# First block's attention: scores from high and low halves in fp32r, head by head

## The chip, the cores and the metric

The kernel runs on one core of one Trainium2 chip. The metric is the time of one execution in device microseconds; several executions are timed and their median is given. The engines named here are TensorE (PE, and PEld for its weight loads), VectorE (DVE), ScalarE (ACT), GpSimd (POOL) and SyncE (SP), which only issues transfers.

## What is computed

The reference runs two transformer models one behind the other on 512 tokens of width 1024. The first (two layers) mixes three things in each layer: a Fourier mix, an attention, and a gated linear recurrence, and then a gated feed-forward part. The change concerns its attention alone: 8 query heads of 64 features on 2 key/value heads, over 256 context keys and 512 token keys. Layer 0 also computes the attention of the 256 context tokens among themselves; layer 1 does not.

```python
def attend(q, k, v):
    s = jnp.einsum('bkgqd,bksd->bkgqs', q, k).astype(jnp.float32) * (HEAD_DIM ** -0.5)
    p = jax.nn.softmax(s, axis=-1).astype(v.dtype)
    return jnp.einsum('bkgqs,bksd->bkgqd', p, v)

def attention_group(ux, uc, base_c, q_gain, k_gain, tabs, ctx_out):
    qx = group_q(apply_axial_rope(q_heads(col(ux, OFF_Q, ATT_W), q_gain), tabs))
    kx = apply_axial_rope(kv_heads(col(ux, OFF_K, ATT_KV_W), k_gain), tabs)
    ...
    k_all = jnp.concatenate([kc, kx], axis=2)
    v_all = jnp.concatenate([vc, vx], axis=2)
    out_x = ungroup(attend_blocked(qx, k_all, v_all))
```

All inputs are float32.

## The kernel before

Every engine has a program of its own, written out by hand; each runs its instructions strictly in order, and they meet through counting semaphores, one per engine (T for PE, A for ACT, V for DVE, G for POOL). A wait names an event, for example `(name, "S", g)`, which stands for the count that the semaphore has after it.

The attention of a layer is a loop of `te_attend`, `ac_attend` and `ve_attend` over tiles `g`. There are four pairs of heads `c` (the two heads `h` of a pair share one key head, `c // 2`), and for each pair a list of tiles of 128 queries: in layer 1 four tiles with 768 keys each, in layer 0 these four and two context tiles with 256 keys each. That makes 16 and 24 tiles.

For one tile PE makes the scores of both heads (L1408): fp32 matmuls whose weights are the 64 x 128 queries of one head and whose moving side are 512 and then 256 keys. Head 0 lies on rows 0 to 63 and head 1 on rows 64 to 127, so the array's two halves are used by turns; the keys stand in `KK` twice, the second time with the halves exchanged (two ACT copies of 64 rows, L1799). Scores go to banks 0 and 1 for head 0, 2 and 3 for head 1. One semaphore count behind the last matmul tells of both heads.

DVE takes the maximum of each head's row (L1534) and scales it (L1536); ACT takes the exponential (L1482) into `PB`, with the row sums. PE turns `PB` block by block (L1422, six 128 x 128 transposes for 768 keys) into banks 4 and 5; ACT copies bank 4 to `PT` (L1492), DVE bank 5 (L1545). PE multiplies the values by `PT` (L1442), two matmuls a block, and spreads the inverse sums (L1446); DVE writes the result (L1557). The order on PE within tile `g` is: turn of head 0, scores of tile `g + 1`, turn of head 1, values of tile `g - 1`. On DVE: copy of head 0, result of tile `g - 2`, maxima of both heads of tile `g + 1`, copy of head 1, reciprocal. On ACT: copy of head 0, inverses, copy of head 1, both exponentials of tile `g + 1`. Banks 4 and 5 are shared by both heads and by all tiles, so every turn waits for the copies of the turn before it.

```python
            for g in range(4 * n):
                if between:
                    between(g, 0)
                turn(g, 0)
                if g + 1 < 4 * n:
                    scores(g + 1)
                if between:
                    between(g, 1)
                turn(g, 1)
                if g:
                    values(g - 1)
```

Ahead of the loop stands the Fourier part (`te_fourier` and its companions), whose last matmuls on PE are L1718; then come the scores of the first tile, then the Fourier part's last product (`te_mixed`, L1757), then the loop. Queries are rotated by POOL pair by pair (`rotated_queries`), from sines that DVE makes one pair ahead (L1583). Behind the attention comes the recurrence, for which SP fetches weight pieces of 512 KB into free space (L550) while the attention runs.

## Time and profile before

| what | value |
|---|---|
| median of 3 runs | 3615.97 us (3609.8 to 3627.21) |
| the profiled execution's own time | 3623.38 us |
| its span, first to last instruction | 3622.1 us |
| PE busy | 3505.3 us, 97% of the span |
| DVE, ACT, POOL busy | 2446.0, 1510.7, 253.8 us |
| attention of layer 0 | 222.8 to 342.0 us |
| attention of layer 1 | 1166.4 to 1259.4 us |

Times within the trace count from the start of the span. A row of order of time has the start, the duration, the engine, the line and what is written from what; "x6" means six instructions of that line in a row, merged, and a bracket at the end gives how long the engine had waited and which instruction released it. For PE, a row's duration runs to the end of the last matmul, which overlaps the start of the next; the distance from one start to the next is what the work costs on PE. An fp32 matmul shows as two records.

### The profile page before, as it was taken

Reading aid. Unit: us, or ns where it says so; the run is one execution under the profiler, and the core shown is the slowest. Engines: PE = TensorE matmul, PEld = TensorE weight load, DVE = VectorE, ACT = ScalarE, POOL = GpSimd, SP = SyncE. Lnnn points to the kernel's source line nnn. Section 1 sums busy time; section 2 is a strip of 40 time slices with the busy share of each in tenths; the row PEclk is TensorE's granted clock in tenths of the full one; section 3 lists DMA queues with packets and bytes.
Section 4 is the critical chain, followed back from the end, with each engine's and each line's share of the span. In section 5 each row is a group of like instructions: output and inputs, shape, how many; then the busy total and the mean of one; then the engine's idle time right before and its main releaser. Section 6 shows DMA issues by size and latency. Waiting matters only on the chain.

```text
span 3622.1 us, 56685 instructions
## 1 busy us (share of the span) xinstructions
PE 3505.3 (97%) x23020; PEld 3089.4 (85%) x23020; DVE 2446.0 (68%) x3781; ACT 1510.7 (42%) x2468; POOL 253.8 (7%) x278
## 2 busy tenths in 40 slices
PE   9998999999999899999999998999999999999998
PEld 6866889999977677899989986789998999888997
DVE  6956766565664666577677776677677767567767
ACT  3245353342432634345434544534354435234434
POOL 1031300000002130000010002010001000011000
PEclk9999899999999989999999999999999999999999
DMA  6611012212243122233223322122232233322222
GB/s 275 246 37 41 13 59 88 88 59 85 79 144 98 59 69 92 93 115 107 105 70 117 105 98 84 59 82 90 103 116 89 88 105 115 113 70 92 90 101 92
DMA packets 83139, 346.90 MB, mean 96 GB/s; under 512 B 11153, under 2 KB 13329, under 8 KB 52929
## 3 DMA queue, kind: packets, MB, share of 16 engines
q1 hardware_dynamic: 68400, 290.62, 23.0%
q0 software_dynamic: 12176, 50.55, 4.1%
q8 instruction: 185, 3.03, 0.4%
q10 hardware_dynamic: 2304, 2.10, 0.2%
q14 instruction: 74, 0.60, 0.1%
HBM read 337.46 MB, written 2.10 MB: 94 GB/s over the span
## 4 chain that ended last, share of the span: by engine, by line
PE 77%; DVE 9%; ACT 4%; issue 3%; DMA 1%; POOL 1%; DVEq 0%; ACTq 0%; POOLq 0%
PE PS L2536 26%; PE PS L620 19%; PE PS L587 19%; PE PS L589 3%; PE PS L1408 2%; DVE WL L564 2%; PE PS L2388 2%; ACT WH L559 2%; DVE nmax_a L1534 2%; PE PS L1422 1%; PE PS L931 1%; DMA raw<-in_panels 1%; PE PS L1442 1%; PE PS L2004 1%; PE PS L2390 1%
## 5 line engine op out<-in xcount | busy, mean ns | idle before, releaser
L564 DVE TENSOR_TENSOR WL<-raw,WH 128x2048 fp32r<-128x2048 f32 x176 | 409.1, 2328 | 181.1 <-ACT WH L559 180.9
L559 ACT ACTIVATE WH<-raw 128x2048 fp32r<-128x2048 f32 x176 | 335.0, 1908 | 286.5 <-PE PS L587 157.5
L2701 DVE TENSOR_TENSOR SL<-raw,SH 128x512 fp32r<-128x512 f32 x264 | 180.2, 687 | 55.0 <-ACT SH L2616 44.0
L2536 PE MATMUL PS<-XH_ff,SH 128*128 128x384 f32 (+1 forms) x512 | 159.6, 312 | 0.0
L620 PE MATMUL PS<-XHq,WH 128*128 128x512 f32 (+1 forms) x448 | 157.1, 351 | 2.6 <-DVE XLq L3095 2.6
L2536 PE MATMUL PS<-XL_ff,SH 128*128 128x384 f32 (+1 forms) x512 | 159.6, 312 | 0.0
L2536 PE MATMUL PS<-XH_ff,SL 128*128 128x384 f32 (+1 forms) x512 | 159.6, 312 | 0.0
L620 PE MATMUL PS<-XHq,WL 128*128 128x512 f32 (+1 forms) x448 | 154.0, 344 | 0.0
L620 PE MATMUL PS<-XLq,WH 128*128 128x512 f32 (+1 forms) x448 | 153.9, 343 | 0.0
L2591 ACT ACTIVATE SH<-raw 128x1024 fp32r<-128x1024 f32 x88 | 92.5, 1051 | 116.0 <-PE PS L587 81.1
L2363 DVE SCALAR_TENSOR_TENSOR X<-PS,mod,X 128x512 f32<-128x512 f32 x104 | 63.4, 643 | 107.7 <-PE PS L589 56.7
L2536 PE MATMUL PS<-XH_b,SH 128*128 128x256 f32 x448 | 127.0, 283 | 0.4 <-ACT SQ L2643 0.4
L2536 PE MATMUL PS<-XH_a,SH 128*128 128x256 f32 x448 | 126.9, 283 | 0.0
L2536 PE MATMUL PS<-XL_a,SH 128*128 128x256 f32 x448 | 126.8, 283 | 0.0
L2536 PE MATMUL PS<-XL_b,SH 128*128 128x256 f32 x448 | 126.8, 283 | 0.0
L2536 PE MATMUL PS<-XH_a,SL 128*128 128x256 f32 x448 | 126.8, 283 | 0.0
L2536 PE MATMUL PS<-XH_b,SL 128*128 128x256 f32 x448 | 126.7, 283 | 0.0
L620 PE MATMUL PS<-XH_b,WH 128*128 128x256 f32 (+1 forms) x352 | 117.6, 334 | 2.6 <-DVE XL_b L3095 2.6
L587 PE MATMUL PS<-HH_ff,WH 128*128 128x512 f32 x304 | 119.1, 392 | 0.9 <-DVE X L2363 0.9
L620 PE MATMUL PS<-XH_a,WH 128*128 128x256 f32 (+1 forms) x352 | 117.7, 334 | 2.1 <-DVE XL_a L3095 2.1
L587 PE MATMUL PS<-HH_ff,WL 128*128 128x512 f32 x304 | 118.9, 391 | 0.0
L587 PE MATMUL PS<-HL_ff,WH 128*128 128x512 f32 x304 | 118.7, 390 | 0.0
(633 smaller groups left out, 11463.8 us busy)
## 6 DMA issues: line engine op xcount, KB each, us to landing
raw<-in_panels SPq DMA_DIRECT2D x202, 1024.0 KB, 4.8
raw<-in_panels SPq DMA_DIRECT2D x248, 256.0 KB, 3.3
ada_win<-in_ada_panels POOLq DMA_DIRECT2D x24, 1024.0 KB, 5.1
piece<-in_ada_panels SPq DMA_DIRECT2D x20, 512.0 KB, 5.9
row<-in_ada_panels POOLq DMA_DIRECT2D x16, 512.0 KB, 5.7
ada_start<-in_ada_panels POOLq DMA_DIRECT2D x6, 1024.0 KB, 13.0
X<-in_xT SPq DMA_DIRECT2D x4, 768.0 KB, 8.0
FX<-in_dft_x POOLq DMA_DIRECT2D x2, 1024.0 KB, 5.8
```

Of the source, the lines that this page charges most:

```text
L559: H.up(ac.activation(WH[s].rearrange("p k n -> p (k n)"), raw[:, n % 2, :], ACT.Copy), n)
L564: L.up(ve.tensor_tensor(WL[s].rearrange("p k n -> p (k n)"), raw[:, n % 2, :], WH[s].bitcast(F32).rearrange("p k n -> p (k n)"), ALU.subtr ...
L587: t = te.matmul(PS[:, j, :], lhsT, x[:, k, 0:SEQ], start=st, stop=end)
L589: t = te.matmul(PS[:, 2 + j, 0:CTX], lhsT, x[:, k, SEQ:TOK], start=st, stop=end)
L620: t = te.matmul(PS[:, to, cols], w[s][:, k, j * P:(j + 1) * P], x(k)[:, cols], start=k == first and q == 0, stop=k == last and q == 2)
L1408: m = te.matmul(PS[:, 2 * h + a // BANK, 0:min(BANK, nk - a)], Q(c, h, q0), K(c, h, k0 + a, min(BANK, nk - a)), start=True, stop=True)
L1534: V.up(ve.tensor_reduce(b["nmax"][h][:], S, AX_X, ALU.max))
L2363: t = ve.scalar_tensor_tensor(X[:, m, a:b], PS[:, 2 * q + j, 0:b - a], mod[:, l, m + g_col, q:q + 1], X[:, m, a:b], ALU.mult, ALU.add)
L2388: t = te.matmul(PS[:, to, :], w[s][:, k, cut], b[x][k][:, 0:SEQ], start=st, stop=end)
L2536: mm = te.matmul(PS[:, banks[f](i), 0:half], w[:, op(up, q), k * P:(k + 1) * P], b[x][t][:, k, :], start=first and k == 0 and r == 0, stop ...
L2591: A.up(ac.activation(SH_[:, op(up, 4):op(up, 4) + 2, :].rearrange("p q n -> p (q n)"), quarter(n, 0, 2), ACT.Copy), (up, "A1 high", i))
L2701: return ve.tensor_tensor(SL_[:, op(up, q), :], src, SH_[:, op(up, q), :].bitcast(F32), ALU.subtract)
```

## The change

The scores of the first block's attention become products of the type fp32r, which is faster to multiply but keeps fewer bits. To keep the precision, queries and keys are split into a high half (the value rounded to fp32r) and a low half (what is left). For each head the weights are a stack on 128 rows, `QS`: the high queries on the 64 rows of the pair's key head (`side`), the low queries on the other 64. The moving side `KS` has the high keys on both halves, so one product over 128 rows gives high x high + low x high. A second one over 64 rows, with the low keys `KL`, adds high x low into the same bank. Low x low is left out.

The high halves are made by ACT: four copies of 64 rows for the keys in place of two, and three copies for each pair of heads (`ac_split_queries`; the third is a helper, `TQ`, on the rows where the low half is computed). The low halves are subtractions by DVE: two for the keys, two for each pair (`ve_low_queries`). For the first pair this stands ahead of the loop; for the pair `c + 1` ACT's copies stand behind the exponentials at the end of the second tile of pair `c`, and DVE's subtractions at the end of its third tile.

Each head's scores are issued apart and have a count of their own: PE does turn of head 0, scores of head 0, turn of head 1, scores of head 1, values. DVE's maximum of head 1 moves behind the copy of head 1. The query stacks lie in space into which SP fetched pieces; SP now waits for the scores of the third pair before the first pieces, and in layer 1 for all scores before the fourth piece. The attention of the second model (`te_moba`) uses the same functions with its old products and its old order.

```diff
--- before.py
+++ after.py
@@ -317,7 +317,8 @@
-        b["KK"] = [shelf.take(f"KK{side}_{l}", [P, TOK]) for side in range(2)]
+        b["KK"] = shelf.take(f"KK_{l}", [P, TOK])
+        b["KL"] = shelf.take(f"KL_{l}", [P, TOK], F32R)
...
@@ -331,13 +332,20 @@
+        b["TQ"] = nc.alloc_sbuf_tensor_at(f"TQ_{l}", [P, TOK], F32R, offset=stats + 4 * TOK)
...
+        b["KS"] = [shelf.take(f"KS{side}_{l}", [P, TOK], F32R) for side in range(2)]
+        b["QS"] = [split_queries(Shelf(stats + 2 * 4 * TOK), 0), split_queries(Shelf(free if l == 0 else dft_at.at), 1)]
...
@@ -543,8 +551,12 @@
             sp.wait_ge(*G[(f"at{l}", 3, "QR")])
+            sp.wait_ge(*T[(f"at{l}", "S", 3 * len(attention1_tiles(l)) - 1, 1)])
+            sp.wait_ge(*V[(f"at{l}", 3, "low queries")])
             for q in range(2 * sum(HG_STEPS[l])):
                 s, h = q % len(pieces), q % 2
+                if l and q == 3:
+                    sp.wait_ge(*T[(f"at{l}", "S", 4 * len(attention1_tiles(l)) - 1, 1)])
...
@@ -1405,11 +1417,25 @@
+            def head_scores(g, h):
+                c, t = divmod(g, n)
+                q0, k0, nk, dm = tiles[t]
+                if t == 0 and h == 0:
+                    te.wait_ge(*queries_ready(c))
+                for k in (2 * h, 2 * h + 1):
+                    wait_bank(k)
+                for a in range(0, nk, BANK):
+                    w = min(BANK, nk - a)
+                    m = products(c, h, q0, k0 + a, w, PS[:, 2 * h + a // BANK, 0:w])
+                T.up(m, (name, "S", g, h))
+                for k in (2 * h, 2 * h + 1):
+                    bank(k, A, name, "exp", g, h)
...
@@ -1456,10 +1486,15 @@
                 turn(g, 0)
                 if g + 1 < 4 * n:
-                    scores(g + 1)
+                    if apart:
+                        head_scores(g + 1, 0)
+                    else:
+                        scores(g + 1)
...
                 turn(g, 1)
+                if apart and g + 1 < 4 * n:
+                    head_scores(g + 1, 1)
                 if g:
                     values(g - 1)
...
@@ -1566,8 +1601,11 @@
                 if g + 1 < 4 * n:
                     maxima(g + 1, 0)
+                    if not apart:
+                        maxima(g + 1, 1)
+                turn(g, 1)
+                if apart and g + 1 < 4 * n:
                     maxima(g + 1, 1)
-                turn(g, 1)
                 inverse(g)
...
@@ -1582,6 +1620,33 @@
+        def ac_split_queries(l, c):
+
+            b, name, n, side = mix1[l], f"at{l}", TOK if l == 0 else SEQ, c // 2
+            ac.wait_ge(*G[(name, c, "QR")])
+            if c == 1:
+                ac.wait_ge(*T[(name, "S", 0, 1)])
+            if c >= 2:
+                ac.wait_ge(*T[(name, "S", (c - 1) * len(attention1_tiles(l)) - 1, 1)])
+            if c:
+                ac.wait_ge(*V[(name, c - 1, "low queries")])
+            for h in (side, 1 - side):
+                A.up(ac.activation(b["QS"][c % 2][h][rows(side), :], queries_of(l, c, h), ACT.Copy))
+            A.up(ac.activation(b["TQ"][rows(1 - side), 0:n], queries_of(l, c, 1 - side), ACT.Copy), (name, c, "high queries"))
+
+        def ve_low_queries(l, c):
+
+            b, name, n, side = mix1[l], f"at{l}", TOK if l == 0 else SEQ, c // 2
+            ve.wait_ge(*A[(name, c, "high queries")])
+            if c >= 2:
+                ve.wait_ge(*T[(name, "S", (c - 1) * len(attention1_tiles(l)) - 1, 1)])
+            for h, high in ((side, b["QS"][c % 2][side][rows(side), :]), (1 - side, b["TQ"][rows(1 - side), 0:n])):
+                V.up(ve.tensor_tensor(b["QS"][c % 2][h][rows(1 - side), :], queries_of(l, c, h), high.bitcast(F32),
+                                      ALU.subtract), (name, c, "low queries"))
...
@@ -1795,13 +1860,15 @@
-            for h in range(2):
-                A.up(ac.activation(b["KK"][1][rows(1 - h), :], b["KK"][0][rows(h), :], ACT.Copy), (at, "keys", h))
+            for side in range(2):
+                for h in (side, 1 - side):
+                    A.up(ac.activation(b["KS"][side][rows(h), :], b["KK"][rows(side), :], ACT.Copy), (at, "keys", side, h))
+            ac_split_queries(l, 0)
...
@@ -1822,8 +1889,13 @@
             ve_query_sines(l, 0)
+            for side in range(2):
+                ve.wait_ge(*A[(at, "keys", side, side)])
+                V.up(ve.tensor_tensor(b["KL"][rows(side), :], keys[rows(side), :],
+                                      b["KS"][side][rows(side), :].bitcast(F32), ALU.subtract), (at, "low keys"))
             ve.wait_ge(*T[(name, "dft", 0, 0)])
             V.up(ve.tensor_copy(b["Z"][:, 0, 0:SEQ], PS[:, 0, :]), (name, "z", 0, 0))
+            ve_low_queries(l, 0)
...
@@ -1849,20 +1921,30 @@
-            te.wait_ge(*A[(name, "keys", 1)])
-            te_attend(name, b, attention1_tiles(l), lambda c, h, q0: b["U"][rows(h), UQ + c, q0:q0 + P],
-                      lambda c, h, k0, n: b["KK"][(c // 2 + h) % 2][rows(h), k0:k0 + n],
-                      lambda c, h, kt: b["VT"][:, kt, rows(c // 2)],
-                      lambda c: G[(name, c, "QR")], None, opening=lambda: te_mixed(l))
+            te.wait_ge(*V[(name, "low keys")])
+            def products(c, h, q0, k0, n, to):
+                side, queries = c // 2, b["QS"][c % 2][h]
+                te.matmul(to, queries[:, q0:q0 + P], b["KS"][side][:, k0:k0 + n], start=True, stop=False)
+                return te.matmul(to, queries[rows(side), q0:q0 + P], b["KL"][rows(side), k0:k0 + n], start=False,
+                                 stop=True)
+            te_attend(name, b, attention1_tiles(l), products, lambda c, h, kt: b["VT"][:, kt, rows(c // 2)],
+                      lambda c: V[(name, c, "low queries")], None, opening=lambda: te_mixed(l), apart=True)
 
         def ac_attention1(l):
-            ac_attend(f"at{l}", mix1[l], attention1_tiles(l), score_scale(l, 0))
+            def other(c, s):
+                if s == 3 and c < 3:
+                    ac_split_queries(l, c + 1)
+            ac_attend(f"at{l}", mix1[l], attention1_tiles(l), score_scale(l, 0), other)
...
+            def other(c, s):
+                if s == 5 and c < 3:
+                    ve_low_queries(l, c + 1)
...
```

On PE, a tile of layer 0 before the change; `PB_a_106` and `PB_a_107` are the probabilities of heads 0 and 1, `KK_0_94` and `KK_0_95` the two copies of the keys, `U_87` the queries, `PT` the turned probabilities:

```order
L1422 MATMUL PS<-M,PB_a_106 128x128 x6
L1408 MATMUL PS<-KK_0_94,U_87 128x512
L1408 MATMUL PS<-KK_0_95,U_87 128x512
L1408 MATMUL PS<-KK_0_94,U_87 128x256
L1408 MATMUL PS<-KK_0_95,U_87 128x256
L1422 MATMUL PS<-M,PB_a_107 128x128 x6
L1442 MATMUL PS<-PT_a_110,VT_96 64x128
L1442 MATMUL PS<-PT_a_111,VT_96 64x128
```

The same tile after it; `QS_0_124` and `QS_0_125` are the stacks of heads 0 and 1, `KS_0_122` the high keys, `KL_95` the low keys:

```order
L1448 MATMUL PS<-M,PB_a_106 128x128 x6
L1927 MATMUL PS<-KS_0_122,QS_0_124 128x512
L1928 MATMUL PS<-KL_95,QS_0_124 128x512
L1927 MATMUL PS<-KS_0_122,QS_0_124 128x256
L1928 MATMUL PS<-KL_95,QS_0_124 128x256
L1448 MATMUL PS<-M,PB_a_107 128x128 x6
L1927 MATMUL PS<-KS_0_122,QS_0_125 128x512
L1928 MATMUL PS<-KL_95,QS_0_125 128x512
L1927 MATMUL PS<-KS_0_122,QS_0_125 128x256
L1928 MATMUL PS<-KL_95,QS_0_125 128x256
L1468 MATMUL PS<-PT_a_110,VT_96 64x128
L1468 MATMUL PS<-PT_a_111,VT_96 64x128
```

The four score matmuls of both heads between the turns became four for head 0; head 1's four now stand behind the turn of head 1 and ahead of the values.

On ACT, from the exponentials at the end of the second tile of layer 0 to those of the next, before:

```order
L1482 ACTIVATE PB_a_106,rsum_a_116<-PS,nmax_a_108,qs_103 128x768
L1482 ACTIVATE PB_a_107,rsum_a_116<-PS,nmax_a_109,qs_103 128x768
L1492 ACTIVATE PT_a_110<-PS 128x384
L1498 ACTIVATE RB_a_114<-PS 128x128
L1492 ACTIVATE PT_a_111<-PS 128x384
L1482 ACTIVATE PB_a_106,rsum_a_117<-PS,nmax_a_108,qs_103 128x768
```

And after; `TQ_120` is the helper:

```order
L1517 ACTIVATE PB_a_106,rsum_a_116<-PS,nmax_a_108,qs_103 128x768
L1517 ACTIVATE PB_a_107,rsum_a_116<-PS,nmax_a_109,qs_103 128x768
L1638 ACTIVATE QS_0_126<-U_87 64x768
L1638 ACTIVATE QS_0_127<-U_87 64x768
L1639 ACTIVATE TQ_120<-U_87 64x768
L1527 ACTIVATE PT_a_110<-PS 128x384
L1533 ACTIVATE RB_a_114<-PS 128x128
L1527 ACTIVATE PT_a_111<-PS 128x384
```

The three copies of the next pair's queries stand between the exponentials and the copy out of bank 4 (`PT_a_110`).

On DVE, from the maxima in the third tile of layer 0 into the fourth, before:

```order
L1545 COPY PT_a_112<-PS 128x384
L1557 TENSOR_TENSOR U_87<-PS,RB_a_115 128x128
L1534 TENSOR_REDUCE nmax_a_108<-PS 128x1
L1536 TENSOR_SCALAR nmax_a_108<-nmax_a_108,qs_103 128x1
L1534 TENSOR_REDUCE nmax_a_109<-PS 128x1
L1536 TENSOR_SCALAR nmax_a_109<-nmax_a_109,qs_103 128x1
L1545 COPY PT_a_113<-PS 128x384
```

And after:

```order
L1648 TENSOR_TENSOR QS_0_126<-U_87,QS_0_126 64x768
L1648 TENSOR_TENSOR QS_0_127<-U_87,TQ_120 64x768
L1580 COPY PT_a_112<-PS 128x384
L1592 TENSOR_TENSOR U_87<-PS,RB_a_115 128x128
L1569 TENSOR_REDUCE nmax_a_108<-PS 128x1
L1571 TENSOR_SCALAR nmax_a_108<-nmax_a_108,qs_103 128x1
L1580 COPY PT_a_113<-PS 128x384
L1569 TENSOR_REDUCE nmax_a_109<-PS 128x1
L1571 TENSOR_SCALAR nmax_a_109<-nmax_a_109,qs_103 128x1
```

Copy of head 1 (`PT_a_111`) and maximum of head 1 (`nmax_a_109`) changed places, and the two subtractions for the next pair's queries stand ahead of the next tile's copy (`PT_a_112`).

## Rows read from the trace of the kernel before

**Rows 1.** Windows of both attention stages: length, engines' busy time, clock, DMA.
```profile
222.80:342.00 119.20, 103.46 (x945) 71.29 (x944) 77.16 (x200) 67.81 (x168) 11.61 (x15) 0.97 0.09 30
...
1166.40:1259.40 93.00, 82.36 (x781) 58.18 (x781) 61.03 (x135) 53.13 (x112) 12.30 (x16) 0.98 0.12 39
```

**Rows 2.** Order of time, a steady tile of layer 1: start, duration, engine.
```profile
1188.59 0.85 PE L1422 MATMUL PS<-M,PB_a 128*128 128x128 f32 x6 [0.50 <-DVE rinv_a L1551]
...
1189.15 0.49 ACT L1492 ACTIVATE PT_a<-PS 128x384 f32<-128x384 f32 x1
...
1189.37 1.56 PE L1408 MATMUL PS<-KK,U 64*128 64x512 f32 x8
1189.47 0.56 DVE L1545 COPY PT_a<-PS 128x384 f32<-128x384 f32 x1 [0.96 <-PE PS L1422]
...
1189.95 0.28 DVE L1557 TENSOR_TENSOR U<-PS,RB_a 128x128 f32<-128x128 f32 x1
...
1190.86 0.87 PE L1422 MATMUL PS<-M,PB_a 128*128 128x128 f32 x6
1190.97 0.96 DVE L1534 TENSOR_REDUCE nmax_a<-PS 128x1 f32<-128x768 f32 x1 [0.74 <-PE PS L1408]
...
1191.66 1.53 PE L1442 MATMUL PS<-PT_a,VT 128*64 128x128 f32 x24
...
1192.10 0.95 DVE L1534 TENSOR_REDUCE nmax_a<-PS 128x1 f32<-128x768 f32 x1
1192.22 0.99 ACT L1482 ACTIVATE PB_a<-PS,nmax_a,qs 128x768 f32<-128x768 f32 x1 [0.29 <-DVE nmax_a L1536]
...
1193.21 0.55 DVE L1545 COPY PT_a<-PS 128x384 f32<-128x384 f32 x1
1193.33 0.99 ACT L1482 ACTIVATE PB_a<-PS,nmax_a,qs 128x768 f32<-128x768 f32 x1
...
1193.91 0.84 PE L1422 MATMUL PS<-M,PB_a 128*128 128x128 f32 x6 [0.50 <-DVE rinv_a L1551]
```

**Rows 3.** Order of time on PE, panel products in fp32r.
```profile
600.11 0.40 PE L587 MATMUL PS<-HL_ff,WH 128*128 128x512 f32 x1
...
601.50 0.40 PE L587 MATMUL PS<-HH_ff,WL 128*128 128x512 f32 x1
```

**Rows 4.** Order of time on PE, layer 0, context tiles to new pair.
```profile
282.92 0.44 PE L1422 MATMUL PS<-M,PB_a 128*128 128x128 f32 x2
...
287.63 0.84 PE L1422 MATMUL PS<-M,PB_a 128*128 128x128 f32 x6 [1.53 <-DVE rinv_a L1551]
...
293.19 0.85 PE L1422 MATMUL PS<-M,PB_a 128*128 128x128 f32 x6 [1.36 <-DVE rinv_a L1551]
```

**Rows 5.** Order of time ahead of the attention of layer 0.
```profile
212.96 1.71 ACT L1799 ACTIVATE KK<-KK 64x768 f32<-64x768 f32 x2
...
222.85 1.56 PE L1408 MATMUL PS<-KK,U 64*128 64x512 f32 x8
```

**Rows 6.** Order of time ahead of the attention of layer 1.
```profile
1152.38 1.14 ACT L1373 ACTIVATE SQ<-U 128x512 f32<-128x512 f32 x2
...
1160.42 1.71 ACT L1799 ACTIVATE KK<-KK 64x768 f32<-64x768 f32 x2 [0.86 <-DVE KK L1816]
...
1166.46 1.56 PE L1408 MATMUL PS<-KK,U 64*128 64x512 f32 x8
```

**Rows 7.** Costliest groups on the page: busy us, mean ns, idle before.
```profile
L2701 DVE TENSOR_TENSOR SL<-raw,SH 128x512 fp32r<-128x512 f32 x264 | 180.2, 687 | 55.0 <-ACT SH L2616 44.0
```

**Rows 8.** Order of time on PE, end of layer 1's attention.
```profile
1259.38 1.93 PE L2085 MATMUL PS<-piece,cv 128*32 128x256 f32 x32 [0.96 <-ACT RB_a L1498]
```

**Rows 9.** DMA issues on the page: count, KB each, us to landing.
```profile
piece<-in_ada_panels SPq DMA_DIRECT2D x20, 512.0 KB, 5.9
```

**Rows 10.** Windows, layer 1, a stretch behind a PE wait (as Rows 1).
```profile
1177.60:1180.20 2.60, 2.60 (x9) 1.13 (x8) 0.56 (x1) 0.23 (x1) 2.31 (x4) 0.57 0.01 2
```

**Rows 11.** Order of time, PE's weight loads, panel products in fp32r.
```profile
600.34 0.19 PEld L587 LDWEIGHTS PS<-HH_ff,WL 128*128 128x128 f32 x1
```

More of the change, by code:

```diff
@@ L333, in program, with split_queries @@
         free = shelf.at
+        b["TQ"] = nc.alloc_sbuf_tensor_at(f"TQ_{l}", [P, TOK], F32R, offset=stats + 4 * TOK)
+        def split_queries(shelf, s):
+            return [shelf.take(f"QS{s}{h}_{l}", [P, TOK if l == 0 else SEQ], F32R) for h in range(2)]
         if l == 0:
@@ L339, in program @@
         b["tab"] = rope_at.take(f"rope_{l}", [P, 2, TOK])
-        assert l or shelf.at <= rope_at.at - 4 * 2 * TOK
+        shelf = Shelf(ada_win + 4 * TOK // P * SEQ if l == 0 else dft_at.at + 4 * SEQ // P * SEQ)
+        b["KS"] = [shelf.take(f"KS{side}_{l}", [P, TOK], F32R) for side in range(2)]
+        b["QS"] = [split_queries(Shelf(stats + 2 * 4 * TOK), 0), split_queries(Shelf(free if l == 0 else dft_at.at), 1)]
+        assert shelf.at <= (rope_at.at - 4 * 2 * TOK if l == 0 else base + 219 * 1024 - 256 - UN * TOK * 4)
         b["FX"] = dft_at.take(f"FX_{l}", [P, SEQ // P, SEQ])
@@ L1393, in rows, with te_attend @@
             return slice(h * HD, (h + 1) * HD)
-        def te_attend(name, b, tiles, Q, K, Vt, queries_ready, kv_ready, banks=range(4), between=None,
-                      opening=None):
+        def te_attend(name, b, tiles, products, Vt, queries_ready, kv_ready, banks=range(4), between=None,
+                      opening=None, apart=False):
             n = len(tiles)
@@ L1407, in scores @@
                     for h in range(2):
-                        m = te.matmul(PS[:, 2 * h + a // BANK, 0:min(BANK, nk - a)], Q(c, h, q0),
-                                      K(c, h, k0 + a, min(BANK, nk - a)), start=True, stop=True)
-                T.up(m, (name, "S", g))
+                        w = min(BANK, nk - a)
+                        m = products(c, h, q0, k0 + a, w, PS[:, 2 * h + a // BANK, 0:w])
+                T.up(m, (name, "S", g, 0), (name, "S", g, 1))
                 for k in banks:
                     bank(k, A, name, "exp", g, k // 2)
+            def head_scores(g, h):
[6 more added lines that the diff above has]
+                for a in range(0, nk, BANK):
+                    w = min(BANK, nk - a)
+                    m = products(c, h, q0, k0 + a, w, PS[:, 2 * h + a // BANK, 0:w])
+                T.up(m, (name, "S", g, h))
+                for k in (2 * h, 2 * h + 1):
+                    bank(k, A, name, "exp", g, h)
             def turn(g, h):
@@ L1449, in values @@
                 bank(to, V, name, "out", g)
-            scores(0)
+            if apart:
+                head_scores(0, 0)
+                head_scores(0, 1)
+            else:
+                scores(0)
             if opening:
@@ L1458, in te_attend @@
                 if g + 1 < 4 * n:
-                    scores(g + 1)
+                    if apart:
+                        head_scores(g + 1, 0)
+                    else:
+                        scores(g + 1)
                 if between:
@@ L1513, in ac_attend, with ve_attend @@
             inverses(4 * n - 1)
-        def ve_attend(name, b, tiles, dest, mask, scale, prep, other=None, opening=None):
+        def ve_attend(name, b, tiles, dest, mask, scale, prep, other=None, opening=None, apart=False):
             n = len(tiles)
@@ L1527, in maxima @@
                 S = flat(2 * h, nk)
-                ve.wait_ge(*T[(name, "S", g)])
+                ve.wait_ge(*T[(name, "S", g, h)])
                 if dm:
@@ L1584, in ve_query_sines, with queries_of @@
                  (f"at{l}", c, "sines"))
+        def queries_of(l, c, h):
+            return mix1[l]["U"][rows(h), UQ + c, 0:TOK if l == 0 else SEQ]
+        def ac_split_queries(l, c):
[18 more added lines that the diff above has]
+                                      ALU.subtract), (name, c, "low queries"))
         def gp_turn_query(l, c):
@@ L1803, in ve_fourier @@
             b, name, at = mix1[l], f"fo{l}", f"at{l}"
-            k, keys = (at, "k"), mix1[l]["KK"][0]
+            k, keys = (at, "k"), mix1[l]["KK"]
             ve.wait_ge(*rope_landed[name])
@@ L1863, in ve_attention1 @@
             ve_mixed(l)
+            def other(c, s):
+                if s == 5 and c < 3:
+                    ve_low_queries(l, c + 1)
             ve_attend(name, b, attention1_tiles(l), lambda c, q0: b["U"][:, UQ + c, q0:q0 + P], None,
-                      score_scale(l, 1), lambda c: ve_query_sines(l, c), None, lambda: ve_mixed_out(l))
+                      score_scale(l, 1), lambda c: ve_query_sines(l, c), other, lambda: ve_mixed_out(l), True)
         UNITS = 2 * LEVELS
@@ L3550, in te_moba, with products @@
             b = mix2[0]
-            te_attend("mo", b, moba_tiles, lambda c, h, q0: b["U"][c][rows(h), q0:q0 + P],
-                      lambda c, h, k0, n: b["U"][4 + c][rows(h), k0:k0 + n],
+            def products(c, h, q0, k0, n, to):
+                return te.matmul(to, b["U"][c][rows(h), q0:q0 + P], b["U"][4 + c][rows(h), k0:k0 + n], start=True, stop=True)
+            te_attend("mo", b, moba_tiles, products,
                       lambda c, h, kt: b["VT"][:, kt, c * P + h * HD:c * P + (h + 1) * HD],
```

## The prediction

> **What bounds the kernel now.** I read the windows first, to see how much TensorE (PE) has left to gain in the two attention stages. They last 119.2 us (layer 0) and 93.0 us (layer 1), with PE busy for 103.46 and 82.36 us of them [rows 1]: 26.4 us of PE idle in all, so no rearrangement alone can bring more than that there. Everything the change touches lies in these 212 us of 3622 and in the few microseconds ahead of each stage.
>
> Then one steady tile of 768 keys in order of time [rows 2]. The reader should follow the loop that closes on itself. PE turns head 0 at 1188.59, multiplies both heads' scores at 1189.37, turns head 1 at 1190.86, multiplies values from 1191.66, and the next tile's turn starts at 1193.91: a period of 5.32 us, in which PE waits for 0.50 (the bracket in that row), so its own work is 4.82. What ends last is VectorE's (DVE) chain. The first maximum starts at 1190.97, when both heads' scores are signalled by one semaphore count; the second maximum is 1.13 later, the copy of head 1's turned probabilities 1.11 after that (1193.21), takes 0.55, and frees bank 5, for which the next turn waits. Sum: 0.78 (turn) + 1.49 (scores) + 0.11 + 1.13 + 1.11 + 0.55 + 0.15 = 5.32. PE's work is only 0.50 behind it: shortening the DVE chain soon meets PE.
>
> **The products.** Before, one tile's two heads cost 1.49 us of PE (1189.37 to 1190.86, rows 2). After, each head takes a 128-row and a 64-row product over 768 columns in fp32r. The nearest row is a panel product of the same type, 512 and 256 columns, each with its own weights: four such pairs take 601.50 - 600.11 = 1.39 us [rows 3]. Two heads by two products is four pairs, so 1.39: the cheaper number format is nearly eaten by the second product. Only 0.10 per tile comes from it. The last row is for 128 rows; I take the same for 64.
>
> **The separate signals.** In the new order PE does turn 0, scores 0, turn 1, scores 1, values. DVE does copy 0, out, maximum 0, copy 1, maximum 1. From the turn at 0: scores of head 0 end at 0.78 + 0.70 = 1.48 and are visible at 1.59; DVE's copy runs at 0.88 and its output step at 1.36 (1189.47 and 1189.95, rows 2), so the maximum starts at 1.64, the exponential 1.25 later (1190.97 to 1192.22) at 2.9, and with a step of 1.11 it is done at 4.0. DVE copies head 1 at 2.8, starts its maximum at 3.3; its exponential runs from 4.5 to 5.6. The next turn needs PE free (4.82 - 0.10 = 4.72), head 0's exponential (4.0) and bank 5 (3.3). So PE becomes the bound: 4.72 against 5.32, a gain of 0.60 per steady tile. ScalarE (ACT) has little to spare: head 1's exponential ends 0.9 into the next tile, ACT's copy of 0.49 then ends at 1.4, and PE wants that bank at 1.48.
>
> The terms of the gain:
> - Steady steps from one 768-key tile to the next: 13 in layer 1 and 7 in layer 0 (two more in each layer's start are counted next). 20 x 0.60 = **12.0**.
> - The start of each layer: the first tile has no values to multiply, so its step falls from the chain's 5.32 to the exponential's 4.0, 1.3 each; the step behind it gains almost nothing, as ACT is late there. **2.6** for two layers.
> - Layer 0 goes three times from context tiles (256 keys) back to 768. These steps are long because PE has little work: 282.92 to 287.63 is 4.71, with 1.53 of wait, and the next 5.56 with 1.36 [rows 4]. After: short turn 0.45 + 0.70 + 0.11 + 1.25 + 1.11 = 3.6; then a turn of head 1 held back by ACT to 1.9, plus 0.80 + 0.70 + about 0.85 of values = 4.25. Gain 1.1 + 1.3, three times: **7.2**.
> - Context tiles, where PE hardly waits: between 0 and 0.2 each for eight tiles, taken in the middle, **0.8**.
>
> Together 22.6 us.
>
> **What the split costs.** Each new pair of heads (three times a layer) needs three ACT copies of 64 rows, put behind the exponentials of the second tile. Layer 0's copies are of 768 columns, like the two key copies that take 1.71 us [rows 5]: 3 x 0.855 = 2.57. They are queued ahead of ACT's copy out of bank 4, for which PE's turn of head 1 waits, and behind that turn stand the scores of head 1 and the values. With ACT free at 0.93 the bank comes free at 0.93 + 2.57 + 0.49 = 4.0 where PE wants it at 1.48: 2.5 us of pure PE idle, since PE is now the bound. 3 x 2.5 = **7.5**. In layer 1 the copies have 512 columns; two ACT passes of that length take 1.14 [rows 6], so 3 x 0.57 = 1.71 and a wait of 1.65, three times: **5.0**.
>
> DVE's two subtractions come one tile later, ahead of its copy out of bank 5. A subtraction of 512 columns into fp32r takes 0.69 [rows 7]; 768 columns by proportion about 1.0. They start when DVE is through with the tile, 1.75 - 0.11 - 1.13 - 0.15 = 0.36 before the next turn (PE has the values to do, DVE the last maximum and a reciprocal), so in layer 0 the copy starts at 1.65 in place of 0.88 and PE's turn of head 1 slips by 0.7, in layer 1 by 0.1: 3 x 0.8 = **2.4**.
>
> Ahead of the stage: in layer 0, ACT's copies start at 212.96 [rows 5]; four key copies and three query copies end at 212.96 + 7 x 0.855 = 218.95, two subtractions of 1.0 at 221. PE wants the queries at 222.85, the start of its scores; its transform matmuls cover this, with 1.9 to spare, so nothing, or 0.3 if the subtractions are held up. In layer 1 the cover is shorter: 1160.42 [rows 6] + 4 x 0.855 + 1.71 = 1165.55, + 2 x 0.69 + 0.1 = 1167.0 against PE's 1166.46: 0.6. Take **0.8** for both.
>
> The weight pieces of the next stage are issued later by SyncE: they now wait for scores, since the query halves lie in their space. In layer 1 three of them wait for the last tile's scores, and PE reads pieces at 1259.38, as soon as attention ends [rows 8]. From the last scores to that end stand one values product, two turns and two values, some 0.8 + 0.8 + 3 x 1.75 = 6.9 us, and a piece lands in 5.9 [rows 9]. I cost it at nothing; without that cover it would be 2 or 3 us, once. The panel loads behind them on SyncE's queue find their readers far later.
>
> Costs 7.5 + 5.0 + 2.4 + 0.8 = 15.7. **Sum: 15.7 - 22.6 = -6.9 us.**
>
> **The clock.** PE's granted clock fell in three places to its lower level, 1.2 of 2.4 GHz (a mean of 0.57 over 2.6 us [rows 10], and twice the like in layer 0), each time behind a PE wait; the loss is 2.6 x 0.43 = 1.1 each. The waits go away and the new ones behind the splits are as long; I let 3.4 us of gain and up to 6.6 of loss (six splits) stand as bounds, and take zero.
>
> **Against the clock time.** The profiled execution took 3623.4 us, its span 3622.1; less 6.9 that is 3616.5. The three runs' median is 3616.0 (7.4 below the profiled one), so I forecast 3616 - 7 = **3609**.
>
> **The rivals.**
> - The stalls weigh less than I count. If half the split work is hidden (ACT is busy for 67.81 of 119.2 and 53.13 of 93.0 us, rows 1) and the three clock falls vanish: -6.9 - 7.5 - 3.4 = -18, **3598**. For it: much idle ACT. Against: the queue is in order, and the copies stand ahead of the one that PE waits for. 0.15.
> - The separation brings little. The chain scores 1, maximum 1, exponential 1, ACT copy, turn 1 has a length of 1.61 + 1.25 + 1.11 + 0.54 = 4.5 us; were it 0.5 longer by its semaphores, the step is 5.0 and 20 x 0.3 are lost: -1, **3615**; and if nothing is gained on steady tiles, +5, 3621. 0.18. Its sign: PE waiting in every tile ahead of the turn of head 1.
> - Slower: the weight loads come into the open. A load in the panel rows takes 0.19 us [rows 11] and lies hidden there, as four pairs with eight loads in 1.39 show (rows 3). If the loads between 128-row and 64-row products are not hidden, a tile has eight of them: 1.5 us more, a step of 6.2, hence 32 big tiles x 1.5 less the gains that PE would have waited anyway, roughly +45 from before, **3660**. It decides from a pair of heads at about 1.6 us: 0.2 above mine over 32 tiles eats the 6.9. 0.07.
>
> A rule of the Trainium skill speaks for this last case (page "TensorE: Matmul & The Clock Gate", Part 3, The mechanism): a weight load runs beside matmuls in flight only if it goes to other row groups, and here they share them. By that rule the sum would be the 3660 above. The panel rows, all on 128 rows, do not bear it out.
>
> **How the numbers follow.** Forecast 0.60, rivals 0.15, 0.18 and 0.07. Leaving out the last and half of the first, the range is **3595 to 3624**. A measurement of this kernel can tell about 0.5%, 18 us: faster by more than that is most of the first rival and a little of the forecast's tail, 0.17; slower is the last and a little of the second, 0.08; within, 0.75.
>
> **What would show it.** Steady tiles of about 4.7 us with PE almost without a wait; a pair of heads at about 1.4; six PE waits of 2.5 and 1.65 released by ACT's probability copy, right behind the query copies; layer 1 starting its scores 0.6 later. I am wrong if a steady tile stays above 5.0, if a pair costs over 1.6, or if the split waits are under 1 us.

## The result, and the profile after

The changed kernel takes **3653.58 us** (median of four, 3652.57 to 3656.11), the kernel before on the same chip 3618.18: a ratio of **1.0099, interval 1.0079 to 1.012**. It is 1% slower, where I had forecast 0.2% faster and a range that ended at 3624. The profiled execution took 3656.11 us, its span 3654.8.

First the windows of both attention stages, each from the first scores on PE to the first product with a weight piece behind the attention. The columns are those of [rows 1]: length, busy time of PE, its weight loads, DVE, ACT and POOL with their counts, granted clock, DMA. After:

```profile
224.70:359.94 135.24, 126.99 (x947) 90.27 (x946) 85.18 (x207) 75.28 (x178) 11.64 (x15) 0.94 0.08 26
1184.67:1293.38 108.71, 102.95 (x776) 72.39 (x777) 66.53 (x141) 57.29 (x121) 11.99 (x15) 0.95 0.10 34
```

Before, cut at the same two events:

```profile
222.85:342.60 119.75, 103.41 (x945) 71.31 (x945) 77.45 (x200) 67.95 (x169) 11.61 (x15) 0.97 0.09 30
1166.46:1259.38 92.92, 82.28 (x778) 58.16 (x778) 61.01 (x135) 53.13 (x112) 12.24 (x16) 0.98 0.12 39
```

The stages are 15.49 and 15.79 us longer, 31.3 together, which is most of the 32.7 by which the two profiled executions differ. PE, which I had at about the same work, is busy for 23.58 and 20.67 us more, with the same number of instructions to within two. Its idle time fell, from 16.34 to 8.25 and from 10.64 to 5.76. The waits did not grow; the matmuls did. And the granted clock is lower: 0.94 and 0.95 for 0.97 and 0.98.

Now a steady tile of layer 1 in order of time on PE, after (start, duration, line, tiles; it answers to [rows 2]):

```profile
1217.98 0.88 PE L1448 MATMUL PS<-M,PB_a 128*128 128x128 f32 x6
1218.61 0.47 PE L1927 MATMUL PS<-KS,QS 128*128 128x512 f32 x1
1219.02 0.50 PE L1928 MATMUL PS<-KL,QS 64*128 64x512 f32 x1
1219.45 0.38 PE L1927 MATMUL PS<-KS,QS 128*128 128x256 f32 x1
1219.76 0.38 PE L1928 MATMUL PS<-KL,QS 64*128 64x256 f32 x1
1220.07 0.88 PE L1448 MATMUL PS<-M,PB_a 128*128 128x128 f32 x6
1220.70 0.48 PE L1927 MATMUL PS<-KS,QS 128*128 128x512 f32 x1
...
1222.18 1.53 PE L1468 MATMUL PS<-PT_a,VT 128*64 128x128 f32 x24
...
1223.86 0.33 PE L1448 MATMUL PS<-M,PB_a 128*128 128x128 f32 x1
```

From turn to turn it is 1223.86 - 1217.98 = 5.88 us for 5.32 before, and no row has a bracket: PE waits for nothing here. The separate signals did make PE the bound, as intended. But the scores of one head take 1220.07 - 1218.61 = 1.46, and so both heads 2.9, where I had 1.39. The steps of the four products are 0.41, 0.43, 0.31 and 0.31. In the panel rows a 512 and a 256 product step 0.35 together [rows 3]. Each of the four is 0.2 too long, about one weight load [rows 11].

The weight loads themselves, after, in the same tile, show where the time goes:

```profile
1218.59 0.19 PEld L1927 LDWEIGHTS PS<-KS,QS 128*128 128x128 f32 x1
1219.02 0.18 PEld L1928 LDWEIGHTS PS<-KL,QS 64*128 64x128 f32 x1 [0.24 <-issue]
1219.45 0.19 PEld L1927 LDWEIGHTS PS<-KS,QS 128*128 128x128 f32 x1 [0.25 <-issue]
1219.76 0.18 PEld L1928 LDWEIGHTS PS<-KL,QS 64*128 64x128 f32 x1
```

Each load starts in the same hundredth as its own matmul in the fence above (1219.02, 1219.45, 1219.76): it is not ahead of the product that it serves.

What remains at the splits, layer 0, ACT and PE in order of time, after:

```profile
244.43 1.70 ACT L1638 ACTIVATE QS<-U 64x768 fp32r<-64x768 f32 x2
...
246.15 0.84 ACT L1639 ACTIVATE TQ<-U 64x768 fp32r<-64x768 f32 x1
247.01 0.49 ACT L1527 ACTIVATE PT_a<-PS 128x384 f32<-128x384 f32 x1
...
247.60 0.84 PE L1448 MATMUL PS<-M,PB_a 128*128 128x128 f32 x6 [1.67 <-ACT PT_a L1527]
```

It is the wait that I described, behind the three query copies, but 1.67 and not 2.5; in layer 1 it is 1.02 and not 1.65. PE arrives later, since its scores take longer. One more row, the window of 3.6 us two microseconds after the second such wait, has a granted clock of 0.50 throughout, the lower level of 1.2 GHz:

```profile
282.00:285.60 3.60, 3.60 (x28) 3.15 (x30) 2.56 (x5) 1.32 (x4) 0.00 (x0) 0.50 0.00 0
```

### The profile page after: what moved, and what is told of

Its sections match the earlier page's. It is cut to its first block, busy times and chain, and to the rows that moved or that the text cites. A ratio compares the mean times of both kernels' runs of the same rounds, so it can differ in the third digit from the quotient of the medians.

```text
span 3654.8 us, 56745 instructions
## 1 busy us (share of the span) xinstructions
PE 3552.2 (97%) x23020; PEld 3125.5 (86%) x23020; DVE 2468.0 (68%) x3801; ACT 1530.6 (42%) x2496; POOL 255.8 (7%) x278
## 3 DMA queue, kind: packets, MB, share of 16 engines
q1 hardware_dynamic: 68400, 290.62, 22.8%
## 4 chain that ended last, share of the span: by engine, by line
PE 80%; DVE 8%; ACT 4%; issue 3%; POOL 1%; DMA 0%; DVEq 0%; ACTq 0%; POOLq 0%
PE PS L2618 26%; PE PS L632 19%; PE PS L599 18%; PE PS L601 2%; PE PS L1468 2%; PE PS L2470 2%; PE PS L1448 2%; DVE WL L576 2%; ACT WH L571 1%; PE PS L1928 1%; PE PS L1927 1%; PE PS L943 1%; PE PS L2086 1%; PE PS L2472 1%; DVE att L2364 0%
```

## The experiments

The theory that the trace suggests, A in the expectations: a weight load is hidden behind the matmul ahead of it when both use 128 rows, and is not hidden where the rows change from 128 to 64 or back. Its rivals: that the split's copies and subtractions or the lower clock made the stages longer, or that issuing the heads apart did.

**1. All products on 128 rows.** The low keys stand on both halves, so that the second product has 128 rows as well (low x low comes in with it). Two more subtractions by DVE ahead of the stage; copies, signals and order as in the changed kernel.

```diff
-                te.matmul(to, queries[rows(side), q0:q0 + P], b["KL"][rows(side), k0:k0 + n], start=False, stop=True)
+                te.matmul(to, queries[:, q0:q0 + P], b["KL"][side][:, k0:k0 + n], start=False, stop=True)
...
+                for h in (side, 1 - side):
+                    V.up(ve.tensor_tensor(b["KL"][side][rows(h), :], keys[rows(side), :],
+                                          b["KS"][side][rows(side), :].bitcast(F32), ALU.subtract), (at, "low keys"))
```

> The second product goes over 128 rows too: the low keys stand on both halves (two more subtractions by VectorE ahead of each layer's loop), so low x low is added as well. Theory A, that a weight load shows whenever a 64-row product follows or precedes a 128-row one: the four products of a head fall from 1.46 us to the 0.70 of the panel products, a steady tile from 5.88 to about 4.7, the whole to about 3611 us (the forecast's 3609 and some 2 us for the added subtractions). Rival B, that loads show in this loop for another reason (the same queries loaded again, transposes of another type between them): a head stays at 1.46, the whole at 3654 to 3657.

Measured: 3617.96 us, ratio 1.0006 (0.9997 to 1.0016). Of the 1% all but 0.06% is gone; the 3611 that I expected is missed by 7 us, which the paragraph on the sum below takes up. A steady tile of layer 1 on PE, this kernel:

```profile
1194.37 0.87 PE L1449 MATMUL PS<-M,PB_a 128*128 128x128 f32 x6
1194.99 0.48 PE L1929 MATMUL PS<-KS,QS 128*128 128x512 f32 x1
1195.31 0.39 PE L1930 MATMUL PS<-KL,QS 128*128 128x512 f32 x1
1195.54 0.28 PE L1929 MATMUL PS<-KS,QS 128*128 128x256 f32 x1
1195.66 0.28 PE L1930 MATMUL PS<-KL,QS 128*128 128x256 f32 x1
1195.98 0.84 PE L1449 MATMUL PS<-M,PB_a 128*128 128x128 f32 x6
1196.58 0.48 PE L1929 MATMUL PS<-KS,QS 128*128 128x512 f32 x1
...
1197.46 1.53 PE L1469 MATMUL PS<-PT_a,VT 128*64 128x128 f32 x24
...
1199.14 0.55 PE L1449 MATMUL PS<-M,PB_a 128*128 128x128 f32 x3
```

And its weight loads:

```profile
1194.97 0.19 PEld L1929 LDWEIGHTS PS<-KS,QS 128*128 128x128 f32 x1
1195.08 0.19 PEld L1930 LDWEIGHTS PS<-KL,QS 128*128 128x128 f32 x1
1195.31 0.19 PEld L1929 LDWEIGHTS PS<-KS,QS 128*128 128x128 f32 x1
1195.55 0.19 PEld L1930 LDWEIGHTS PS<-KL,QS 128*128 128x128 f32 x1
```

The load for the product at 1195.31 starts at 1195.08, that for 1195.54 at 1195.31: 0.23 ahead. The products step 0.32, 0.23, 0.12, and the period is 4.77. A head takes 0.99 and 0.88, so a pair 1.87: far below 2.9, but above the panel's 1.39. The product with twice the rows is the cheaper one here.

**2. The order 128, 128, 64, 64.** The products of the changed kernel, but both banks' first products ahead of both second ones. Two changes of rows per head in place of four.

```diff
-                for a in range(0, nk, BANK):
-                    w = min(BANK, nk - a)
-                    m = products(c, h, q0, k0 + a, w, PS[:, 2 * h + a // BANK, 0:w])
+                for part in range(2):
+                    for a in range(0, nk, BANK):
+                        w = min(BANK, nk - a)
+                        m = products(c, h, q0, k0 + a, w, PS[:, 2 * h + a // BANK, 0:w], part)
...
```

> The same products of a head in another order: both 128-row ones (512 and 256 columns), then both 64-row ones. Theory A: only the loads at a change of the row count show, two of four, or three if a 64-row load behind a 64-row product shows too; a head takes 1.08 or 1.27 in place of 1.46, the whole comes to about 3633 or 3643 us. Rival B: no change, 3654 us.

Measured: 3626.48 us, ratio 1.0033 (1.002 to 1.0047). PE in order of time, this kernel (rows of one line are merged, x2):

```profile
1220.71 0.87 PE L1449 MATMUL PS<-M,PB_a 128*128 128x128 f32 x6
1221.34 0.60 PE L1929 MATMUL PS<-KS,QS 128*128 128x512 f32 x2
1221.87 0.62 PE L1930 MATMUL PS<-KL,QS 64*128 64x512 f32 x2
1222.42 0.87 PE L1449 MATMUL PS<-M,PB_a 128*128 128x128 f32 x6
```

A head takes 1222.42 - 1221.34 = 1.08: the products' own 2 x 0.35 = 0.70 and two loads of 0.19. So the load from 64 rows to 64 is hidden too, on the very same rows, and it is the change that costs. That rules out that a 64-row product is slow as such. The copies, subtractions and signals are those of the changed kernel, and by order alone 0.0099 - 0.0033 of 3616 went, 24 us. The head takes the 1.08 that I expected; the whole is 6.5 us below the expected 3633. Why a load waits at a change of rows, no run here shows.

One rival is left: in experiments 1 and 2 the loads that are hidden bring the same queries again, so a reload of equal weights might be the cheap case. On 128 rows the panel of the kernel before rules it out. There the weights change from `WH` to `WL` at this row:

```profile
600.46 0.39 PE L587 MATMUL PS<-HH_ff,WL 128*128 128x512 f32 x1
```

Its load starts at 600.34 [rows 11], 0.12 ahead, and four pairs with such changes among them still take 1.39 [rows 3]. A load of other weights from 64 rows to 64 was not tried.

**3. The new products, one signal for both heads.**

```diff
-                      lambda c: V[(name, c, "low queries")], None, opening=lambda: te_mixed(l), apart=True)
+                      lambda c: V[(name, c, "low queries")], None, opening=lambda: te_mixed(l))
...
-                      score_scale(l, 1), lambda c: ve_query_sines(l, c), other, lambda: ve_mixed_out(l), True)
+                      score_scale(l, 1), lambda c: ve_query_sines(l, c), other, lambda: ve_mixed_out(l))
```

> The new products, but both heads issued and signalled together and VectorE's two maxima together, as before the change. If the separate signals are worth what the prediction gave them: the chain 0.63 + 2.92 + 0.11 + 1.13 + 1.11 + 0.55 + 0.15 = 6.6 us bounds a steady tile in place of TensorE's 5.88, about 18 us more, 3672 us. Rival: TensorE's work bounds the tile either way, 3654 us.

Measured: 3686.54 us, ratio 1.0191 (1.0168 to 1.0213); slower than I expected here. With these products the separate signals are worth 0.0092 of 3616, 33 us. PE, this kernel:

```profile
1234.34 0.88 PE L1448 MATMUL PS<-M,PB_a 128*128 128x128 f32 x6
1234.97 0.47 PE L1927 MATMUL PS<-KS,QS 128*128 128x512 f32 x1
...
1237.91 0.88 PE L1448 MATMUL PS<-M,PB_a 128*128 128x128 f32 x6
...
1240.95 0.85 PE L1448 MATMUL PS<-M,PB_a 128*128 128x128 f32 x6 [0.48 <-DVE rinv_a L1586]
```

The scores of both heads last from 1234.97 to 1237.91, 2.94, and DVE's chain behind them closes the loop as it did before: the period is 6.61, the 5.32 of before and the 1.45 by which the scores grew, less 0.16. Over the 20 steady steps that is 20 x (6.61 - 5.88) = 14.6 us. Most of the rest goes with the clock: the stages have 0.87 over 156.32 us and 0.92 over 122.94, a loss of 0.13 x 156.32 + 0.08 x 122.94 = 30.2 us against the changed kernel's 13.6 (worked out below).

**4. The old products, the heads apart.** The fp32 products of the kernel before, with the changed kernel's order and signals and without its splits. The diff is against the changed kernel and shows the call alone.

```diff
-            te_attend(name, b, attention1_tiles(l), products, lambda c, h, kt: b["VT"][:, kt, rows(c // 2)],
-                      lambda c: V[(name, c, "low queries")], None, opening=lambda: te_mixed(l), apart=True)
+            te_attend(name, b, attention1_tiles(l), lambda c, h, q0: b["U"][rows(h), UQ + c, q0:q0 + P],
+                      lambda c, h, k0, n: b["KK"][(c // 2 + h) % 2][rows(h), k0:k0 + n],
+                      lambda c, h, kt: b["VT"][:, kt, rows(c // 2)],
+                      lambda c: G[(name, c, "QR")], None, opening=lambda: te_mixed(l), apart=True)
```

> The kernel before with the separate signals alone: fp32 scores on 64 rows, no split, no halves. If the two heads' matmuls overlapped on the two halves of the array only because they were issued by turns: a head alone takes 1.3 us, the pair 2.66 in place of 1.49, a steady tile 5.9 in place of 5.32, the whole about 3634 us. Rival, no overlap to lose: the pair stays at 1.5, a tile takes 4.8, the whole about 3600 us.

Measured: 3638.67 us, ratio 1.0063 (1.0046 to 1.008). PE, this kernel:

```profile
1206.44 0.88 PE L1436 MATMUL PS<-M,PB_a 128*128 128x128 f32 x6
1207.25 1.55 PE L1423 MATMUL PS<-KK,U 64*128 64x512 f32 x4
1208.73 0.87 PE L1436 MATMUL PS<-M,PB_a 128*128 128x128 f32 x6
1209.54 1.55 PE L1423 MATMUL PS<-KK,U 64*128 64x512 f32 x4
...
1212.70 0.55 PE L1436 MATMUL PS<-M,PB_a 128*128 128x128 f32 x3
```

One head's four records take 1.48; before, both heads' eight took 1.49 [rows 2]. The two heads stand on different halves of the array's rows, and in turns they cost as much as one. Apart, that is lost, and the tile grows to 6.26, more than the 5.9 that I expected. So the separate signals by themselves are a loss with the old products, and a gain with the new ones (experiment 3).

**5. Fewer splits.** Experiment 1 with the splits of the third and fourth pair of queries left out.

```diff
-                side, queries = c // 2, b["QS"][c % 2][h]
+                side, queries = c // 2, b["QS"][min(c, 1)][h]
...
-                if s == 3 and c < 3:
+                if s == 3 and c < 1:
...
-                if s == 5 and c < 3:
+                if s == 5 and c < 1:
```

> The kernel with all products on 128 rows (3617.96 us, 1.0006 of the kernel before) with the splits of the queries of the third and fourth pair left out, so that pairs 1 to 3 are all multiplied with the second pair's queries: that part of the computation is missing. Everything else, products, signals, exponentials, sums and outputs, is as it was. It measures what two thirds of the splits inside the loop cost. Theory C (the splits are what eats the gain of the shorter products): by the stalls seen, 2 pairs x 2 layers x 1.6 us of TensorE waiting for ScalarE = 6.4, and the wait for VectorE ahead of a pair in layer 1, 2 x 0.6 = 1.2, so 7.6 us less: 3610, ratio 0.9985. By my prediction's own terms (12.5 of ScalarE and 2.4 of VectorE, two thirds of them) 9.9 us less: 3608. Theory D (the splits lie beside other work, and what is missing is elsewhere): 3618, ratio 1.0006.

Measured: 3613.35 us, ratio 0.9977 (0.9966 to 0.9988). Against experiment 1 that is 0.0029 of 3618, 10.5 us, or 5 to 16 by the two intervals, around the 9.9 of my own terms; D is out. Part of it may be the clock, which those terms do not hold: in its trace layer 0's stage has 1.00 where experiment 1 has 0.97, and 0.03 x 119.76 is 3.6 us.

**6. The splits hidden.** Experiment 1, with nothing left out. One copy of 128 rows makes both heads' high halves, between the exponentials of the second tile; one move of 64 rows follows in the third tile; DVE's subtractions stand in two slots; the second key head's low keys are made in the loop.

```diff
-            for h in (side, 1 - side):
-                A.up(ac.activation(b["QS"][c % 2][h][rows(side), :], queries_of(l, c, h), ACT.Copy))
-            A.up(ac.activation(b["TQ"][rows(1 - side), 0:n], queries_of(l, c, 1 - side), ACT.Copy), (name, c, "high queries"))
+            A.up(ac.activation(b["QS"][c % 2][side][:, 0:n], mix1[l]["U"][:, UQ + c, 0:n], ACT.Copy), (name, c, "high queries"))
...
+            def within(c, t, s):
+                if c < 3 and (t, s) == (1, 1):
+                    ac_high_queries(l, c + 1)
+                if c < 3 and (t, s) == (2, 0):
+                    ac_moved_queries(l, c + 1)
...
+                for part, at in enumerate((5, 7) if l == 0 else (3, 5)):
+                    if s == at and c < 3:
+                        ve_low_queries(l, c + 1, part)
+                if c == 0 and s == (9 if l == 0 else 7):
+                    ve_low_keys(l, 1)
```

> The kernel with all products on 128 rows, its split spread out and nothing left out: one ScalarE copy of 128 rows makes both heads' high halves, put between the two exponentials of the second tile of a pair, one copy of 64 rows follows in the third tile, VectorE's two subtractions stand in two different steps of its loop instead of one after the other, and the low keys of the second key head are made in the loop instead of ahead of it. ScalarE has two instructions less per pair (three copies become two). Theory C (the splits eat the gain): the six stalls of 1.6 us at L1528 go to under 0.5 each, which is 6 x 1.2 = 7; the waits for VectorE ahead of the pairs of layer 1, 3 x 0.6 = 1.8, go; two of four subtractions ahead of each stage go, about 2 x 1 us a layer where TensorE waits for them, up to 4: 3618 - 13 = 3605, ratio 0.997. Theory D (the copies cost ScalarE's time wherever they stand, since ScalarE is what ends a tile): only the copy less per pair shows, 6 x 0.7 = 4: 3614, ratio 0.9994. A third: a copy between the exponentials delays the second head's values of that tile and the gain of the others is given back there: 3618.

Measured: **3596.38 us, ratio 0.9937 (0.9924 to 0.995)**: faster than both kernels, and by more than I expected even under C. (Its profiled execution, at 3607.34, is the longest of its six.) Experiment 1 had its waits for ACT at the size that I predicted; one of layer 0, that kernel, PE:

```profile
237.84 1.14 PE L1449 MATMUL PS<-M,PB_a 128*128 128x128 f32 x6 [2.25 <-ACT PT_a L1528]
```

In layer 0 these waits were 2.25, 2.53 and 2.53, in layer 1 1.61 to 1.66, and none of them is left. In their place PE waits once in each layer, 0.58 and 0.72, for a DVE copy that stands behind the second key head's subtractions. ACT in order of time, this kernel, where the copies now stand:

```profile
238.02 0.84 ACT L1639 ACTIVATE QS<-U 128x768 fp32r<-128x768 f32 x1
238.95 0.99 ACT L1517 ACTIVATE PB_a<-PS,nmax_a,qs 128x768 f32<-128x768 f32 x1
...
240.60 0.84 ACT L1644 ACTIVATE QS<-U 64x768 fp32r<-64x768 f32 x1
241.46 0.49 ACT L1527 ACTIVATE PT_a<-PS 128x384 f32<-128x384 f32 x1
```

A copy of 128 rows takes the 0.84 of one of 64. The stages, experiment 1:

```profile
218.17:337.93 119.76, 100.57 (x947) 83.62 (x946) 83.83 (x207) 75.26 (x178) 11.78 (x16) 0.97 0.09 30
1162.13:1253.24 91.11, 81.09 (x777) 67.49 (x778) 65.05 (x141) 57.14 (x121) 10.33 (x13) 0.98 0.12 39
```

and this kernel:

```profile
223.41:332.17 108.76, 97.66 (x946) 80.86 (x945) 85.42 (x209) 71.91 (x175) 11.63 (x15) 1.00 0.10 33
1158.43:1241.85 83.42, 79.22 (x776) 66.67 (x777) 66.48 (x143) 54.84 (x118) 12.62 (x17) 1.00 0.14 44
```

They are 11.00 and 7.69 us shorter, and the clock is at 1.00 in both. Of the 18.7, PE's busy time makes 2.91 + 1.87 = 4.8, which is about the clock (0.03 x 119.76 + 0.02 x 91.11 = 5.4), and its idle time 13.9. Which of the edits brought how much was not tried apart.

## Why the prediction was wrong

**The products: the step that failed.** "Two heads by two products is four pairs, so 1.39", and "The last row is for 128 rows; I take the same for 64." Measured in the changed kernel: 2.9. The mistake is in that last sentence. The rows that I took the price from have all their products on 128 rows; the change puts 128 and 64 by turns, and at every such change the load of 0.19 stands in the open (experiments 1 and 2). On 128 rows throughout, a head's products come near the panel's price: in experiment 1 0.32, 0.23 and 0.12, and 0.21 to 0.32 from the fourth to the next row, 0.88 to 0.99 in place of 0.70. Its pair of 1.87 still lies above the 1.6 that I gave as a sign of being wrong; the tile comes out near my sum because the turns ahead of the scores are shorter than I had them, 0.62 and 0.60 for 0.78 and 0.80. Its two heads and two turns take 1197.46 - 1194.37 = 3.09 us; in my sum they were 0.78 + 0.70 + 0.80 + 0.70 = 2.98.

The third rival was this case: "the weight loads come into the open", with its step of 6.2 (measured 5.88) and 3660 (measured 3653.58). I gave it 0.07 because the panel rows spoke against it, but they couldn't: they have no change of rows in them. The rule of the Trainium skill that I set beside it (page "TensorE: Matmul & The Clock Gate", Part 3, The mechanism), that a load runs beside matmuls in flight only on other row groups, gives the right sign here, and the trace agrees with it at each change from 128 rows to 64 and back. It does not agree between equal shapes: 128 to 128 and 64 to 64 share their rows, and in experiments 1 and 2 they are hidden. There the measurement decides. The same section also names a background weight buffer as a case in which a load is pulled ahead; that would fit the equal shapes, but no run here shows the buffer itself.

**The separate signals.** Right as a mechanism: PE became the bound of the steady tile, without a wait in the rows of after. The predicted 4.72 is 4.77 in experiments 1 and 6. In the changed kernel it is 5.88, so that the 20 steps that were to give 12.0 us cost 20 x 0.56 = 11.2. What I did not see is that the gain belongs to the two parts together (experiment 4).

**Starts and context tiles.** The first step of layer 1 was to be 4.0 and the next nearly the old one. In experiment 6 they are 3.94 and 5.16 (turns at 1163.35, 1167.29 and 1172.45). The steps from context tiles to a new pair, 4.71 and 5.56 before [rows 4], were to be 3.6 and 4.25; experiment 1 has 3.55 to 3.58 and 4.41 to 4.42, a gain of 2.3 a pair for the 2.4 that I counted, and the changed kernel 4.14 and 4.97. (In experiment 6 one of the three is 4.18, behind the key subtractions.) The next step, which I counted as steady, is 5.16 in experiment 1 (258.12 to 263.28) and so gains 0.15, not 0.60. The context tiles do not gain either: the step into the first takes 4.05 before and 4.32 in experiment 1, the next 3.04 and 3.17 (3.36 in the changed kernel).

**The splits.** The waits for ACT were sized right for the kernel that I had in mind: 2.5 and 1.65 predicted, 2.25 to 2.53 and 1.61 to 1.66 in experiment 1. In the changed kernel they shrink to 1.67 and 1.02, covered by the longer scores. DVE's part was too small in layer 1: 0.1 for each pair, and experiment 1 has waits of 0.60 to 0.62 for the subtraction. They are not the wait that I described: what waits is the new pair's first scores, not the turn of head 1. In layer 0 that turn slips by 0.1, 1.0 and 0.3 where I had 0.7 each. Two thirds of both terms were 9.9; experiment 5 has 10.5, with the interval and the clock as said there.

**Ahead of the stages.** Layer 1's scores do wait for the subtraction, 0.82 in the changed kernel where I had 0.6. With the two more subtractions of experiment 1 the wait is 3.21:

```profile
1162.13 0.47 PE L1929 MATMUL PS<-KS,QS 128*128 128x512 f32 x1 [3.21 <-DVE QS L1649]
```

In layer 0 the scores stand right behind the last transform matmuls, without a wait for the subtractions, in the changed kernel and in experiment 1. Whether they start later, the traces can't tell: experiments 1 and 5 do the same work up to there and start their scores at 218.17 and 225.82.

**The clock.** I set it at zero, with up to 6.6 of loss. By the granted clock, after loses 0.06 x 135.24 + 0.05 x 108.71 = 13.6 us in its stages, before 0.03 x 119.75 + 0.02 x 92.92 = 5.5 (I had 3.4 for it): a loss of 8.1 more, about a quarter of what the stages grew. The falls stand behind waits, as at 282.00, and with the split's waits hidden the clock stays at 1.00. But the length of the waits alone does not decide it. Experiment 1 has longer ones and loses 0.03 x 119.76 + 0.02 x 91.11 = 5.4, and behind its wait of 1.61 in layer 1 the clock is 1.00 (1181.00 to 1184.40). What else decides, the runs leave open.

**The weight pieces** cost nothing, as I had it: the first product with a piece waits 0.97 for ACT at the end of layer 1, as it did before [rows 8].

**The sum.** My gains came to 22.6 us; with the loads hidden and the split out of the way, experiment 6 gains 0.0063 x 3621 = 22.8, its interval 18 to 28. That the two agree so well is luck in good part: the steady steps and the context tiles gave less than I counted, and the clock, which I had at zero, about 5.5. Experiment 1 shows that the loads are not the whole miss. It is the kernel that I had in mind, but for two more subtractions a layer, and is 0.0006 x 3616 = 2.2 us slower than before (-1 to 6) where the sum had 6.9 faster. Of these 9.1 us the rows give 7.2: the steady steps gain 17 x 0.55 + 3 x 0.15 = 9.8 for 12.0; the context tiles lose 4 x (0.27 + 0.13) = 1.6 where they were to gain 0.8; and layer 1 waits 3.21 for 0.6 at its start, most of which the added subtractions make.

## What to carry to other kernels

A price for a matmul holds only for the sequence that it was read from: before taking one from another stage, look whether the shapes of neighbouring products change there as they will here, and read the start of each weight load against the start of its own matmul. Where a product needs fewer rows than its neighbours, pad it to the same rows, or put equal ones in a row. Work that is added to an engine with idle time belongs into the gap in which nothing waits for what is queued behind it; at the end of a tile two thirds of the split cost about 10 us here, and spread out it left PE no wait for ACT's copies behind it.

## What the runs showed of the hardware

- A load of 0.19 us is hidden between products of equal rows, 128 or 64, and is exposed at each change between them: a head's four products took 1.46 with four changes, 1.08 with two, and 0.88 to 0.99 with none.
- Two 64-row fp32 heads on different halves of the rows, issued by turns, took 1.49 together, and one of them alone 1.48.
- DVE's subtraction of 64 x 768 took 0.95 at its least; ahead of layer 0 two of them, while POOL multiplied, took 2.43 and 1.37 in the changed kernel.
